# Differential attention over eight pairs: scores of two heads in turn, the query's rotation on GpSimd, a reordered front

### What does this kernel compute?

```python
def reference(x, c, ctx, c_ctx, ...):              # x 1024 x 1024, ctx 256 x 1024, all float32
    for i in range(2):                             # layer 0: attention, layer 1: chunk MLP
        mod_x = silu(c) @ w_ada[i] + b_ada[i]      # shift, scale, gate for mixer and FFN
        mod_c = silu(c_ctx) @ w_ada[i] + b_ada[i]
        hx = modulate(rms_norm(x, g_mix_pre[i]), sh_m, sc_m)
        if i == 0:
            hc = modulate(rms_norm(ctx, g_mix_pre[i]), csh_m, csc_m)
            # q, k, v by w_qkv; q and k of x rotated (rope_2d), 16 heads of 64; keys: ctx and x
            # p = softmax(q k^T / 8); w = p[even head] - lam * p[odd head]; o = w v (8 pairs, 128 wide)
            yx = (rms_norm(o, g_subln) * (1 - lam_init)) @ w_attn_out
        else:
            yx = chunk_mlp(hx, ...)                # gelu, layer norm, spatial gating of 128-token chunks
        x = x + g_m * rms_norm(yx, g_mix_post[i])
        fx = swiglu(modulate(rms_norm(x, g_ffn_pre[i]), sh_f, sc_f), ...)   # hidden 2816
        x = x + g_f * rms_norm(fx, g_ffn_post[i])
    return x
```

### What does the change do?

- Scores: both heads of a pair are issued in turn, one on partitions 0-63 and one on 64-127, into five PSUM banks, at the start of a round. Query, keys, and transposes change banks to fit; TensorE's round begins only when the next query has been read out. The query's low x low product is dropped.
- The query's rotation and split go from VectorE to GpSimd, behind the two weight splits of that round. query_sum moves to the end of VectorE's round, before its last jobs; both maxima stand at the start; the difference comes ahead of key_low(p, 0), in two instructions. ScalarE copies the transposes before key_high(p, 1).
- Front: the context row takes c's place in PSUM for the context's dots; ScalarE modulates all eight tiles of segments 2 to 4; six jobs run between the segments; JOBS_V is 38. Round 7 has no jobs, round 6 has five at its end.
- Projection: the last difference and the late modulation swap places, and pieces 0 and 1 come before the last transposes.
- Later stages: VectorE and ScalarE scale x by the inverse rms into y_gated and TensorE transposes it; the gate row is made by eight transposes of a broadcast column, with no diagonals.

```diff
-JOBS_V = 34
-JOBS_STEP = [(2, 4), (3, 3), (3, 3), (3, 3), (3, 3), (3, 3), (3, 3), (2, 2)]
+JOBS_V = 38
+JOBS_STEP = [(0, 2, 3), (1, 2, 3), (1, 2, 3), (1, 2, 3), (1, 2, 3), (1, 2, 3), (1, 1, 5), (0, 0, 0)]
...
+        s_ps = [ps[:, e * TA:(e + 1) * TA] for e in range(2)]
...
+            def scores(pair):
+                wait(pe, exp_done, 2 * pair)
+                places = {0: {2: 1024, 0: 0, 1: 512}, 1: {0: TA + 256, 1: TA + 768, 2: TA}}
+                for n, turn in enumerate(zip(places[0].items(), places[1].items())):
+                    for part in ((0, 0), (0, 1), (1, 0)):
+                        for e, (c, place) in enumerate(turn):
+                            if n == 2 and e == 1 and part == (0, 0):
+                                pe.wait_ge(s_first, pair + 1)
+                            rows_, (lo, hi) = slice(e * DH, (e + 1) * DH), K_CHUNKS[c]
+                            done = pe.matmul(ps[:, place:place + hi - lo], q_hl[rows_, part[0]], k_hl[rows_, part[1], lo:hi],
+                                             start=part == (0, 0), stop=part == (1, 0))
...
             def query(p):
...
                 for k in range(KT):
...
+                    pe.matmul(bank[4][:, 0:2 * P].rearrange("p (l t) -> p l t", l=2), w[:, 0, k], h[:, 0, :, k, 0:P],
+                              start=k == 0, stop=False)
+                    done = pe.matmul(bank[4][:, 0:P], w[:, 1, k], h[:, 0, 0, k, 0:P], start=False, stop=k == KT - 1)
...
             for p in range(NPAIR):
                 if p >= 1:
                     pe.wait_ge(q_ready, p)
                     pe.wait_ge(k_lo, 2 * p)
                     pe.wait_ge(kctx_lo, p)
-                    scores(p - 1, 0)
+                    pe.wait_ge(q_read, p + 1)
+                    scores(p - 1)
                 key(p, 0)
-                if p >= 1:
-                    scores(p - 1, 1)
...
+                for k in range(KT):
+                    gate = G[:, s["s"] * KT + k:s["s"] * KT + k + 1].to_broadcast([P, P])
+                    done = pe.transpose(bank[gate_bank(s) + k // 4][:, k % 4 * P:(k % 4 + 1) * P], gate, ident)
...
-                        done = pe.matmul(pre_tile(k), x_res[:, k * P:(k + 1) * P], rstd_diag[:], start=True, stop=True)
+                        done = pe.transpose(pre_tile(k), yt[:, k * P:(k + 1) * P], ident)
...
+            def change_c(row_, dots):
+                act.wait_ge(dot_done, dots)
+                act.wait_ge(c_kept, 1)
+                act.activation(c_row_ps, row_[:], ACT.Copy).then_inc(c_changed, 1)
...
-                    dot(ada0_rows(j, 1), cctx_row[:], modc[:, j:j + 1], ada0_rows(j, 1))
+                    dot(ada0_rows(j, 1), c_row_ps, modc[:, j:j + 1], ada0_rows(j, 1), dot_done)
...
+                steps.did(dve.scalar_tensor_tensor(out=w_diff[:, T:TA], in0=prob1[:, 0:C], scalar=coef, in1=prob0[:, T:TA],
+                                                   op0=ALU.mult, op1=ALU.add))
+                steps.sync()
+                dve.scalar_tensor_tensor(out=w_diff[:, 0:T], in0=prob1[:, C:TA], scalar=coef, in1=prob0[:, 0:T], op0=ALU.mult,
                                          op1=ALU.add).then_inc(w_ready, 1)
...
+            query_sum(0)
             for p in range(NPAIR):
-                query_sum(p)
+                first = JOBS_V + sum(sum(n) for n in JOBS_STEP[:p])
                 if p >= 1:
                     maximum(p - 1, 0)
+                    maximum(p - 1, 1)
                 if p >= 2:
                     out_norm(p - 2)
...
+                jobs_upto(first + JOBS_STEP[p][0])
                 key(p, 0)
                 if p >= 1:
-                    maximum(p - 1, 1)
-                query_split(p)
+                    difference(p - 1)
                 key_low(p, 0)
                 if p >= 2:
                     out_low(p - 2)
-                if p >= 1:
-                    difference(p - 1)
+                jobs_upto(first + sum(JOBS_STEP[p][:2]))
                 key(p, 1)
                 key_ctx_low(p)
...
                 key_low(p, 1)
...
+                if p + 1 < NPAIR:
+                    query_sum(p + 1)
+                jobs_upto(first + sum(JOBS_STEP[p]))
...
+            def query(p):
+
+                pool.wait_ge(q_swapped, p + 1)
+                steps.did(pool.tensor_tensor(q_cos, q_full[:], trig[:, 0, 0:P], ALU.mult))
+                steps.did(pool.tensor_tensor(q_part[:], q_part[:], trig[:, 1, 0:P], ALU.mult))
+                steps.sync()
+                steps.did(pool.tensor_tensor(q_part[:], q_part[:], q_cos, ALU.add))
+                wait(pool, s_ready, p)
+                steps.sync()
+                steps.did(pool.tensor_copy(q_hl[:, 0], q_part[:]))
+                steps.sync()
+                pool.tensor_tensor(q_hl[:, 1], q_part[:], q_hl[:, 0].bitcast(F32), ALU.subtract).then_inc(q_ready, 1)
...
             for p in range(NPAIR + 1):
                 for r in (2 * p + 2, 2 * p + 3):
                     if r < NUNIT:
                         split_lo(NWV + r)
+                if 0 < p < NPAIR:
+                    query(p)
```

250 lines of the change are left out of this document (108 added, 142 removed).

### What did one profiled run look like?

The page is one execution under the profiler, slowest core; times in us unless marked ns, Lnnn a source line. Parts: engine busy times, 40 slices in busy tenths (PEclk is TensorE's granted clock), DMA queues, the critical chain, the costliest instruction groups (busy, mean ns, idle before and its releaser), DMA issues.

```text
span 705.9 us, 7449 instructions; the slowest of 8 cores (675.5 to 705.9 us)
## 1 busy us (share of the span) xinstructions
PE 618.8 (88%) x2720; PEld 507.4 (72%) x2720; DVE 560.2 (79%) x748; ACT 329.9 (47%) x414; POOL 90.4 (13%) x58
## 2 busy tenths in 40 slices
PE   5486979999689999988989398999988988999996
PEld 2265758888578897877877276888867766888885
DVE  3998889666788889989789487999987586878782
ACT  4456343213022232242232467777768446766750
POOL 0146001402202303302300110000000100000000
PEclk9999978888768889999999698999997866888887
DMA  8992501999944544543521999999999654999930
GB/s 250 341 335 102 178 1 39 308 321 308 313 171 150 178 149 149 179 152 147 149 90 61 296 329 329 332 341 342 347 327 340 233 190 167 305 341 343 356 144 30
DMA packets 32022, 161.74 MB, mean 229 GB/s; under 512 B 3441, under 2 KB 3825, under 8 KB 20721
## 3 DMA queue, kind: packets, MB, share of 16 engines
q1 hardware_dynamic: 29106, 150.77, 63.4%
q10 hardware_dynamic: 2880, 10.49, 4.4%
HBM read 160.72 MB, written 0.52 MB: 228 GB/s over the span
## 4 chain that ended last, share of the span: by engine, by line
PE 29%; DVE 28%; issue 23%; DMA 13%; ACT 5%; POOL 1%; ACTq 0%; SPq 0%; DVEq 0%; POOLq 0%
DMA ada_ring<-in_w_adaT 9%; PE ps L512 6%; PE ps L513 6%; PE ps L514 6%; DVE ada_ring L1094 5%; DVE ada_first L1094 4%; DMA post_raw<-in_w_post 3%; DVE post_split L1286 2%; PE ps L605 2%; DVE small L1204 2%; PE ps L589 2%; DMA ada_first<-in_w_adaT 2%; PE ps L590 2%; PE ps L591 2%; DVE rope_partner L1242 2%
## 5 line engine op out<-in xcount | busy, mean ns | idle before, releaser
L1286 DVE TENSOR_TENSOR post_split<-post_raw,post_split 128x2048 fp32r<-128x2048 f32 x82 | 184.2, 2287 | 32.4 <-ACT post_split L935 32.3
L935 ACT ACTIVATE post_split<-post_raw 128x2048 fp32r<-128x2048 f32 x82 | 153.6, 1910 | 24.5 <-DMA post_raw<-in_w_post 14.6
L512 PE MATMUL ps<-post_split,hT 128*128 128x512 f32 x208 | 89.4, 430 | 0.0
L513 PE MATMUL ps<-post_split,hT 128*128 128x512 f32 x208 | 87.0, 418 | 0.0
L514 PE MATMUL ps<-post_split,hT 128*128 128x512 f32 x208 | 86.7, 417 | 0.0
L589 PE MATMUL ps<-h_all,wqk_split 128*128 128x512 f32 (+1 forms) x192 | 73.8, 384 | 6.1 <-DVE rope_partner L1245 6.1
L512 PE MATMUL ps<-wv_split,h_all 128*128 128x512 f32 x160 | 69.4, 434 | 8.2 <-DVE h_all L1113 5.0
L590 PE MATMUL ps<-h_all,wqk_split 128*128 128x512 f32 (+1 forms) x192 | 72.0, 375 | 0.0
L591 PE MATMUL ps<-h_all,wqk_split 128*128 128x512 f32 (+1 forms) x192 | 71.9, 374 | 0.0
L1094 DVE CUSTOM_DVE_ANT_0 ada_ring<-ada_ring,c_row 128x1024 f32<-128x1024 f32 x46 | 65.6, 1455 | 4.9 <-DMA ada_ring<-in_w_adaT 4.8
L513 PE MATMUL ps<-wv_split,h_all 128*128 128x512 f32 x160 | 68.2, 426 | 0.0
(11 more groups left out here) (160 smaller groups left out, 1082.9 us busy)
## 6 DMA issues: line engine op xcount, KB each, us to landing
post_raw<-in_w_post SPq DMA_DIRECT2D x82, 1024.0 KB, 10.7
ada_ring<-in_w_adaT SPq DMA_DIRECT2D x80, 512.0 KB, 5.1
ada_first<-in_w_adaT SPq DMA_DIRECT2D x8, 1024.0 KB, 20.8
w_raw<-in_w_qk ACTq DMA_DIRECT2D x16, 512.0 KB, 4.2
x_seg<-in_x_segs SPq DMA_DIRECT2D x5, 1024.0 KB, 15.2
...
```

The source lines that it names most:

```text
L512: pe.matmul(acc_, x_hi, w_hi_, start=first and n == 0, stop=False)
L513: pe.matmul(acc_, x_hi, w_lo_, start=False, stop=False)
L935: act.activation(pws[:, q % PSPLIT, 0], praw[place][:], ACT.Copy).then_inc(p_hi, 1)
L1286: dve.tensor_tensor(pws[:, q % PSPLIT, 1], praw[PRAW_PLACE[q][0]][:], pws[:, q % PSPLIT, 0].bitcast(F32), ALU.subtract).then_inc(p_lo, 1)
```

### What were the times without the change?

| | us |
|---|---|
| median of 3 runs (713.17 to 713.44) | 713.23 |
| the profiled execution | 707.73 |
| its span, slowest core (6) | 705.9 |
| its span, fastest core (1) | 675.5 |
| busy on core 6: TensorE | 618.8 (88%) |
| VectorE | 560.2 (79%) |
| ScalarE | 329.9 (47%) |
| GpSimd | 90.4 (13%) |
| DMA | 161.74 MB, mean 229 GB/s |

### What was expected?

No single engine bounds it: TensorE and weight-row dots in front, VectorE in attention, DMA in projection and first FFN, TensorE's clock in the last FFN. Gains 10.3 + 9.7 + 9.2 + 3.7 = 32.9 off 713.2 gave 680 us, range 662 to 697.

### What happened to the run time?

Faster: a run takes 3.8% less time than it did.

The changed kernel takes **685.12 us** (median of 4 runs, 684.43 to 686.93) against 713.2 before (710.95 to 713.44, 4 runs on the same chip): a ratio of 0.962, 95% interval 0.959 to 0.965. In two later groups of runs, each on a chip of its own beside the kernel before, the ratio was 0.968 (0.961 to 0.975) and 0.966 (0.958 to 0.973). The first four variants (query on VectorE, scores in order, transpose later, jobs spread) had only the kernel before beside them on their chip (720.6 us), so their medians can't be set against the changed kernel's at all.

A forecast was written before the change was run, and what follows sets the result against it.

The forecast's parts named there:

- signs that the prediction gave for being wrong: Rounds staying at 26 us or falling to 22, projection still short of DMA, or granted clock falling in the first FFN.
- Front: Start to first scores: context dots from PSUM and an earlier key chunk bring scores at 193 against 203.35, gaining 10.3 us.
- A pair: One round of two heads: VectorE decides, 25.2 to 25.4 us against 26.3, including waits for GpSimd's port.
- Rival (d): Slower: GpSimd's five query operations take 2 us each, 10 us in place of 3 a pair: 729 us; chance 0.04.
- TensorE's floor: TensorE's own time for a pair of heads: 23.87 less 1.6, that is 22.3 us.
- The pairing: Score matmuls of two heads side by side on row halves: 2.1 us instead of 3.7, worth only 0.2 a pair.
- Rival (b): Locks between VectorE and GpSimd are missed, 22.5 to 23.5 us a pair: 665 us; chance 0.11.
- (a): The port takes all: 27.5 us a pair, and the projection gains only 5: 697 us; chance 0.12.
- round 7: Last pair's round, without splits or query: VectorE comes 9 us late but does no job, 22.3 us against 23.2.
- The projection: Output projection: weights issued near 355 remove TensorE's long stop; 26.3 us from last scores against 35.5, gaining 9.2.
- Rival (c): Clock: first FFN at low clock, 111 us instead of 98, total 693; or last FFN at full, 667; chance 0.14.
- Later stages: Transposition by eight transposes: 1.5 us for each of two stages, 0.5 for the first; with gate diagonals 3.7 in all.

The follow-up runs named there:

- query on VectorE: Changed kernel with the query's rotation and split moved from GpSimd back to VectorE: 697.22 us, where the kernel before took 720.6.
- scores in order: Changed kernel with all nine score matmuls of the first head ahead of the second head's nine, instead of in turns: 702.35 us.
- transpose later: Changed kernel with out_transpose(p-2) moved behind key(p, 1) in TensorE's queue: 682.65 us; run again 675.99, beside the changed kernel's 670.93.
- jobs spread: Changed kernel with round 6's five last jobs cut to two and the other three moved into round 7: 676.7 us.
- short splits: Changed kernel with work left out: GpSimd's low half of a weight unit covers 128 of 1024 columns: 653.6 us, changed kernel 670.9.
- third execution: The changed kernel unaltered, run again in another group on another chip: 670.93 us (664.69 to 679.32), where the kernel before took 707.5.
- old transposition: Changed kernel with sixteen matmuls against a diagonal again ahead of each later stage, instead of eight transposes: 698.27 us against 697.23.

### Why was the prediction right, and where it wasn't?

**The total.** 680 was forecast in a range of 662 to 697; 685.1 was measured. Of the 32.9 us of gain, the medians show 28.1 and the spans of the two profiled executions 23.1: the profiled execution of the kernel before (707.7) was faster than its median (713.2), that of the changed kernel was not. The sign and the range held. But one of the signs that the prediction gave for being wrong did come: the granted clock fell in the first FFN. The terms are compared in the spans:

**Front, 10.3 forecast, 10.7 measured.** The working by VectorE's dots is confirmed: 1759 to 1214 ns on 16 dots was 8.7, and putting them back cost 6.5 on VectorE and up to 8.0 at the first exponential. TensorE's side was less exact: the values ended at 167.5 on core 5, not 172, but the stop ahead of the key chunk that I had taken away came back as 6.07 us ahead of the scores. I had the rotation of chunk 0 end at 183 and nothing behind it; there key_low took 2.03 and the first job 3.40 beside GpSimd's splits. The cores vary: the first scores start between 186.4 (core 6) and 193.6 (core 2).

**A pair, 25.3 to 25.4 forecast, 24.3 measured.** VectorE decides, as forecast, at 23.63 busy. The lock was forecast at 3.8 on the difference and measured 3.4 (1.36 and 2.0 on its two parts); GpSimd's query was forecast at 0.7 and measured 0.45 (0.25 on key_low, 0.20 on a job): 3.8 together instead of 4.5. VectorE's own work was 23.63 - 3.8 = 19.8 instead of 20.1, and its waits 24.28 - 23.63 = 0.65 as forecast; that makes the 1.0 us. The five operations are not 0.45 each beside VectorE but 1.44, 0.90, 1.27, 1.10 and 0.46, 5.2 us in all; they end at 286.55 and q_raw is written again at 289.17, so nothing waits for them. Alone they take 0.46, 0.46, 0.41, 0.29 and 0.47, as estimated; the 0.45 that the prediction looked for in a working round is not there. Rival (d) wanted 4.7 us a pair more than this estimate in order to decide; it was 2.9 more, and VectorE paid 0.45 of it. By the Trainium skill ("GPSIMD Engine Reference", Elementwise) a two-input operation takes 1.96 times VectorE's time, which from VectorE's 0.28 would be 0.55 each, an estimate; alone it is 1.64 times, and beside VectorE up to 5. TensorE's floor of 22.3 was too high, by the short splits: 21.25. The pairing was costed from 3.7 to 2.1; at full clock the kernel before took 1.6 us for each head's nine matmuls, 3.2 together, and the changed one takes 1.9 to the next matmul's start. The sum took 25.4 a pair, where the prediction's own working gave 25.2; that is 1.2 us over six rounds. And that VectorE decides holds at a granted clock of 1.00 (24.29 us); at 0.81 TensorE is busy for the whole of 24.47, which the working at full clock did not look at. Rival (b), 22.5 to 23.5 a pair, did not happen, and (a), 27.5, neither.

**The step that failed: round 7, 22.3 forecast, 29.35 measured.** I wrote that VectorE comes 9 us late into round 7 but does no job there, and let the lateness vanish. It doesn't: out_transpose(5) stands between the two key chunks in TensorE's queue and waits for out_norm(5), which stands on VectorE behind the maxima and these behind the five jobs that wait for DMA. Here are the last job, which was done 11.3 us into the round and not 9, and the chain that ended last from there up to the transpose at 352.85 (start, length, work):

```profile
348.44 1.23 DVE L1121 CUSTOM_DVE_ANT_0 ada_ring<-ada_ring,c_row 128x1024 f32<-128x1024 f32 x1 [1.58 <-DMA ada_ring<-in_w_adaT]
```

```profile
349.68 2.80 DVE small L1223 x2
352.48 0.33 DVE small L1277
```

Moving that transpose took the 6.81 us stop away and 3.1 us off the last two rounds; spreading the jobs took 3 us; both together no more. So this error of 7 us was hidden in the sum by six rounds that were 1.1 us shorter each: first to last scores was forecast at 174.7 and measured at 175.1, which looks like a hit and is two errors.

**The projection, 9.2 forecast, 5.5 measured.** The mechanism was right: the pieces were issued at 350, the long stop went, and holding the stream back costs 10.5 us. The size was off. The sum ran from the last scores to the last matmul of the projection: 35.4 us before (387.8 to 423.2), 26.3 forecast, and 29.9 measured (367.73 to 397.61); the first residual comes 1.8 us behind that in both kernels. So 3.6 us are missing. Three places cost time that a sum of works doesn't hold. The difference of the last pair is done at 378.3, but its transposes stand behind pieces 0 and 1 in TensorE's queue, and these began late by the stop of 3.30; the transposes start at 380.32, 2.0 us later. And the last norm (387.20) is followed on VectorE by two piece splits before the low half of the last output, for which TensorE waits:

```profile
387.20 0.41 DVE L1277 TENSOR_SCALAR small<-ps,small 128x128 f32<-128x128 f32 x1 [0.77 <-POOL small L1538]
387.52 4.48 DVE L1296 TENSOR_TENSOR post_split<-post_raw,post_split 128x2048 fp32r<-128x2048 f32 x2
391.93 0.34 DVE L1281 SCALAR_TENSOR_TENSOR o_split<-ps,small,o_split 128x128 fp32r<-128x128 f32 x1
```

```profile
392.32 0.79 PE L508 MATMUL ps<-post_split,o_split 128*128 128x512 f32 x1 [4.33 <-DVE o_split L1281]
```

ScalarE's high half was there at 388.40, so this order costs 391.93 - 388.40 = 3.5 us. Then the twelve matmuls behind that stop take 5.29 us, at a granted clock of 0.50 (392.32 to 397.61), where the twelve from 384.62, at 1.00, took 2.8: 2.5 us more. These three are 8.0 us together, more than the 3.6 missing, so other terms of the sum were shorter than forecast, and the trace alone doesn't part them. I had a sum of works there, where the order of two queues and the clock behind a stop count as well. (No run moved any of the three.)

**The first FFN, 0 forecast, +10.3 measured.** Rival (c), with 0.14 in both directions, is what happened in the profiled execution, at the price that I gave it for this case (111 us against 98 for TensorE, 693 in all; the stage took 113.6). The other later stages were 3.7 and 4.3 us shorter, of which part is again clock: core 6 before had 0.79 in the second FFN, core 5 after 0.84. In the third execution of the changed kernel, the FFN was 101.6 and the time 664.69. The reason given for the full clock before, that DMA starves TensorE there, is not borne out: TensorE was busy for 99.3 of 103.3 us then (window 425.0 to 528.3), and is idle for 4 us at either clock now. So 680 lies between what the changed kernel takes at full clock and at low clock; a single median doesn't test a term of 3 us here.

**Later stages, 3.7 forecast.** The old transposition costs 1 to 2.3 at nearly equal clock, where 3.5 was forecast: the transposes with the wait between them take 2.74 us, not 1.1. The gate row was not tried by itself, and its share stays open.

Open as well is whether the change makes the low clock of the first FFN likelier. The one profiled execution of the kernel before had it on no core (102.6 on the mean), the changed kernel on 12 of 24 and its variants on anything from none to all eight; without more profiles of the kernel before this can't be told.
